# Paged decode attention, output projection and routing in one stage, with twelve page chunks moved behind the prompt attention

## What was changed

The two stages become one block. The 34 decode units no longer take a slot each: the 32 prompt slots and the one behind them take 22 of them (two a tile for three tiles, three a tile for five, and one), and the other 12 are done in the steps of the first six tiles of the mix, two a step; step six drains the last of them. w_out is loaded during the last prompt tile, the router's and the shared expert's weights behind the last prompt head. Buffers of the two stages share memory, psS serves attention scores, the head output and the shared expert's output in turn, and the slot table is filled with its default entries at the stage's start. In a step TensorE now does tile t's transposes, router and shared gate first, then the head output of tile t+1, then the shared expert's output. The decode tile's attention output goes from s_om to the head output without passing through memory. The buffers of the expert weights are declared in the expert stage.

```diff
+    per_tile = (2, 2, 2, 3, 3, 3, 3, 3)
+    slot_units = []
+    for n in per_tile:
+        first = sum(per_tile[:len(slot_units) // H])
+        slot_units += [first, None, first + 1, first + 2 if n == 3 else None]
+    slot_units += [sum(per_tile)]
+    lead = slot_units[-1] + 1
+    mix_units = [(lead + 2 * t, lead + 2 * t + 1) if lead + 2 * t < NU + 2 else (None, None) for t in range(NT)]
+
...
+                def load_mix(t):
+                    u = t % 2
+                    n = KD if t < TP else H
+                    sp.dma_start(oT[:, u, 0:n], d["oT"][t, :, 0:n]).then_inc(m_tile_in[u], 16)
+                    sp.dma_start(x[:, u], d["x"][t]).then_inc(m_tile_in[u], 16)
+
...
+                    if k == N - H:
+                        sp.wait_ge(p_qrT, TP)
+                        sp.wait_ge(c_qrT, TP)
+                        sp.wait_ge(lat_stored[0], 32 * (NT // 2 + 1))
+                        sp.wait_ge(lat_stored[1], 32 * (NT // 2))
+                        sp.dma_start(w_out[:], d["w_out"]).then_inc(w_out_in, 16)
+                    if k == N - 1:
+                        sp.wait_ge(scored, N)
+                        load_mix(0)
+                        sp.dma_start(g_bc[:], d["g_ffn"].partition_broadcast(P)).then_inc(m_in, 16)
+                    if k == N:
+                        sp.wait_ge(turned, N)
+                        sp.dma_start(w_r[:], d["w_router"]).then_inc(m_w_in, 16)
+                        sp.wait_ge(o_done, N)
+                        sp.dma_start(w_sh[:], d["w_sh"]).then_inc(m_w_in, 16)
+                        sp.dma_start(w_dn[:], d["w_sh_down"]).then_inc(m_w_in, 16)
+                        load_mix(1)
+
+                for t in range(NT):
+                    u, (va, vb) = t % 2, mix_units[t]
+                    more_k(va)
+                    if t + 2 < NT:
+                        sp.wait_ge(m_rooted, t + 1)
+                        load_mix(t + 2)
+                    sp.wait_ge(n_ready, t + 1)
+                    sp.dma_start(d["n2"][t], n2[:, u]).then_inc(n_stored[u], 16)
+                    more_v(va)
...
+                    more_k(vb)
+                    more_v(vb)
+                    sp.wait_ge(m_acc_ready, t + 1)
+                    sp.dma_start(d["acc"][t], hh[:, u]).then_inc(acc_stored[u], 16)
...
+                for t in range(NT):
+                    va, vb = mix_units[t]
+                    more_k(va)
+                    if t:
+                        scatter(t - 1)
+                    if t == TP - 1:
+                        pool.wait_ge(h_done, TP)
+                        pool.memset(zeros[:], 0.0).then_inc(zeros_ready, 1)
+                    more_v(va)
+                    more_k(vb)
+                    more_v(vb)
+                scatter(TP)
+                pool.wait_ge(table_stored[0], 128 * (TP // 2 + 1))
...
+                def mix(t):
+                    u = t % 2
+                    pe.wait_ge(m_tile_in[u], 32 * (t // 2) + 32)
+                    if t == 0:
+                        pe.wait_ge(w_out_in, 16)
+                        pe.wait_ge(p_ready, N)
+                    if t >= 2:
+                        pe.wait_ge(m_acc_ready, t - 1)
+                    if t == 1:
+                        pe.wait_ge(h_ready, 1)
+                    if t == TP:
+                        pe.wait_ge(so_out, G)
+                    for a in range(2):
...
+                    i.then_inc(h_done, 1)
+
+                def turn_n(t):
+                    pe.wait_ge(n_ready, t + 1)
+                    if t == 0:
+                        pe.wait_ge(pt_low, N)
+                        pe.wait_ge(pt_high, high(N - 1))
+                    else:
+                        pe.wait_ge(hT_ready, t)
+                    for k in range(KD):
+                        i = pe.transpose(psT[:, k], n2[:, t % 2, k * P:(k + 1) * P], ident[:])
+                    i.then_inc(n_turned, 1)
+
+                def route(t):
+                    pe.wait_ge(nT_ready, t + 1)
+                    if t == 0:
+                        pe.wait_ge(m_w_in, 16 * 3)
+                        pe.wait_ge(c_qrT, TP)
+                    else:
+                        pe.wait_ge(slots_ready, t)
+                    for k in range(KD):
+                        i = pe.matmul(psR[:, 0:E], nT[:, k], w_r[:, k], start=(k == 0), stop=(k == KD - 1))
+                    i.then_inc(routed, 1)
+
+                def shared_in(t):
+                    if t == 0:
+                        pe.wait_ge(o_out, N)
+                    else:
+                        pe.wait_ge(hs_ready, t)
+                    for k in range(KD):
+                        i = pe.matmul(psG, nT[:, k], w_sh[:, k], start=(k == 0), stop=(k == KD - 1))
+                    i.then_inc(gated, 1)
+
...
+                def shared_out(t):
+                    pe.wait_ge(hT_ready, t + 1)
+                    pe.wait_ge(h_ready, min(t + 2, NT))
+                    for a in range(2):
+                        for k in range(2):
+                            i = pe.matmul(psS[:, 512 * a:512 * a + 512], hT[:, k], w_dn[:, k, 512 * a:512 * a + 512],
+                                          start=(k == 0), stop=(k == 1))
+                    i.then_inc(shared_done, 1)
+
...
+                mix(0)
+                for t in range(NT):
+                    va, vb = mix_units[t]
+                    unit_scores(va)
+                    turn_n(t)
+                    unit_turns(va)
+                    route(t)
+                    unit_weighs(va)
+                    shared_in(t)
+                    unit_scores(vb)
+                    if t + 1 < NT:
+                        mix(t + 1)
+                    unit_turns(vb)
+                    turn_hs(t)
+                    unit_weighs(vb)
+                    shared_out(t)
+                    rank(t)
...
+                front(0)
+                for t in range(NT):
+                    va, vb = mix_units[t]
+                    unit_exp(va)
+                    more_k(va)
+                    act.wait_ge(n_turned, t + 1)
+                    if t == 0:
+                        act.wait_ge(o_stored[1], 16 * TP // 2)
+                    act.copy(nT[:, 0:4], psT[:, 0:4])
+                    act.copy(nT[:, 4:8], psT[:, 4:8]).then_inc(nT_ready, 1)
+                    act.wait_ge(routed, t + 1)
+                    act.activation(scores_r[:], psR[:, 0:E], ACT.Sigmoid).then_inc(scores_ready, 1)
+                    more_v(va)
+                    act.wait_ge(gated, t + 1)
+                    act.activation(sg[:], psG[:, 0:DE], ACT.Silu).then_inc(silu_ready, 1)
+                    unit_exp(vb)
+                    more_k(vb)
+                    if t + 1 < NT:
+                        front(t + 1)
+                    act.wait_ge(hs_turned, t + 1)
+                    act.copy(hT[:], psT[:, 0:2]).then_inc(hT_ready, 1)
+                    more_v(vb)
 
...
+                residual(0)
+                norm_mix(0)
+                for t in range(NT):
+                    va, vb = mix_units[t]
+                    unit_max(va)
+                    unit_low(va)
+                    choose(t)
+                    unit_add(va)
+                    unit_max(vb)
+                    hidden(t)
+                    weights(t)
+                    if t + 1 < NT:
+                        residual(t + 1)
+                    unit_low(vb)
+                    if t + 1 < NT:
+                        norm_mix(t + 1)
+                    unit_add(vb)
+                    shared(t)
+                    slots(t)
+                    if t == TP - 1:
+                        turn_places()
                 dve.drain()
```

More of the change, by code:

```diff
@@ L1087, in phase_attention @@
     NC = NPAGE // PC
+    NQ = SLOTS // P
+    FAR = 1e30
     HT = H * ST
@@ L1106, in unit, with part @@
         return c // NC * UN + c % NC
+    kept = d["kept"] = ExitStack()
+    ck = Ctx(nc, kept)
+    ident = d["sb_ident"] = ck.sb("kept_ident", [P, P])
+    order = d["sb_order"] = ck.sb("kept_order", [P, E + 1], I32)
+    perm = d["sb_perm"] = ck.sb("kept_perm", [E, E])
+    extra = d["extra"] = nc.dram_tensor("scratch_extra", (P, 4), I32).ap()
     with ExitStack() as st, Semaphores(nc) as s:
         c = Ctx(nc, st)
-        ident = c.sb("at_ident", [P, P])
+        early = c.sb("at_early", [P, 8960])
+        prompt = c.sb("at_prompt", [P, 16896])
+        small = c.sb("at_small", [P, 784])
+        def part(area, at, *shape):
+            n = int(np.prod(shape))
+            ap = area[:, at:at + n]
+            if len(shape) == 2:
+                return ap.rearrange("p (a b) -> p a b", a=shape[0])
+            if len(shape) == 4:
+                return ap.rearrange("p (a b c e) -> p a b c e", a=shape[0], b=shape[1], c=shape[2])
+            if len(shape) == 3:
+                return ap.rearrange("p (a b c) -> p a b c", a=shape[0], b=shape[1])
+            return ap
+        w_uq = part(early, 0, 2, H * W)
+        w_uk = part(early, 1536, H, R)
```

(144 more changed lines are left out.)

592 lines of the change are left out of this document (225 added, 367 removed).

## The program it belongs to

```python
o_lat = attend(q_lat, q_rope, ckv, krope)          # prompt: causal; decode: 64 cached pages of 128 keys each per sequence
o_mla = jnp.einsum('bthr,rhv->bthv', o_lat, lw['mla_w_uv']).reshape(b, t, MLA_V_W)
h = h + jnp.concatenate([o_gdn, o_mla], axis=-1) @ lw['w_out']
h = h + moe_ffn(rmsnorm(h, lw['g_ffn']), lw['w_router'], lw['router_bias'], ...)
# moe_ffn: sigmoid scores over 64 experts, 4 of 8 groups, then 8 experts a token,
# routed experts plus one shared expert (swiglu, 256 wide)
```

## Baseline

| | |
|---|---|
| median of 3 runs | 2895.8 us (2894.0 to 2901.9) |
| profiled execution: its own time | 2897.9 us |
| span in the profile | 2896.0 us |
| TensorE busy | 2481.0 us (86%) |
| VectorE busy | 806.8 us (28%) |
| ScalarE busy | 605.3 us (21%) |
| GpSimd busy | 736.5 us (25%) |
| mean granted TensorE clock | 0.927 |

### One profiled run, no edit

The page is one execution under the profiler, slowest core; times in us unless marked ns, Lnnn a source line. Parts: engine busy times, 40 slices in busy tenths (PEclk is TensorE's granted clock), DMA queues, the critical chain, the costliest instruction groups (busy, mean ns, idle before and its releaser), DMA issues. The chain is left out here.

```text
span 2896.0 us, 43054 instructions
## 1 busy us (share of the span) xinstructions
PE 2481.0 (86%) x15383; PEld 1800.4 (62%) x15383; DVE 806.8 (28%) x2521; ACT 605.3 (21%) x1261; POOL 736.5 (25%) x724
## 2 busy tenths in 40 slices
PE   6999999987366778785799859999999999999697
PEld 5888888877233344443344437777777777777243
DVE  2655555431222233322223331111111111111122
ACT  2233333230021122111122201111111111111233
POOL 0222222221244444441032222222322222222000
PEclk9999999985588899998899969999999999999799
DMA  5000000010688888886321159999999999999111
GB/s 197 13 12 16 16 16 16 9 43 8 214 261 267 285 268 269 269 279 219 118 72 58 58 169 301 295 316 301 294 303 304 310 292 292 310 306 299 42 65 47
DMA packets 339614, 523.44 MB, mean 181 GB/s; under 512 B 34626, under 2 KB 273410, under 8 KB 338564
## 3 DMA queue, kind: packets, MB, share of 16 engines
q1 hardware_dynamic: 279380, 381.30, 39.9%
q0 software_dynamic: 41648, 121.28, 16.2%
q10 hardware_dynamic: 18432, 18.88, 2.0%
HBM read 451.65 MB, written 69.71 MB: 180 GB/s over the span
## 5 line engine op out<-in xcount | busy, mean ns | idle before, releaser
L2539 PE MATMUL p_pG<-p_xT,kept_wg 128*128 128x128 f32 (+2 forms) x2080 | 289.8, 298 | 0.0
L2539 PE MATMUL p_pU<-p_xT,kept_wu 128*128 128x128 f32 (+2 forms) x2080 | 287.5, 296 | 0.0
L2539 PEld LDWEIGHTS p_pG<-p_xT,kept_wg 128*128 128x128 f32 x2080 | 281.4, 192 | 0.4 <-issue 0.4
L2539 PEld LDWEIGHTS p_pU<-p_xT,kept_wu 128*128 128x128 f32 x2080 | 280.6, 191 | 0.0
L2547 PE MATMUL p_pY<-kept_wd,p_hT 128*128 128x512 f32 x520 | 240.5, 605 | 18.5 <-DVE p_hT L2760 17.7
L2513 POOL DMA_INDIRECT p_xg<-scratch_n,p_rows x105 | 100.0, 952 | 456.3 <-DVE p_rows L2739 224.1
L2720 ACT ACTIVATE p_y<-p_pY,p_w_a 128x1024 f32<-128x1024 f32 x65 | 72.4, 1114 | 539.0 <-PE p_pY L2547 523.9
L1353 POOL DMA_INDIRECT at_kt<-in_cacheT,at_rows x128 | 121.4, 949 | 214.4 <-PE at_ssS L1528 151.5
L2760 DVE TENSOR_TENSOR p_hT<-p_sg,p_pU 128x384 f32<-128x384 f32 (+2 forms) x65 | 31.1, 479 | 512.1 <-PE p_pU L2539 512.1
L1523 PE MATMUL at_ssS<-at_kt,at_qg 128*32 128x512 f32 x512 | 82.8, 774 | 105.5 <-issue 105.5
L2547 PEld LDWEIGHTS p_pY<-kept_wd,p_hT 128*128 128x128 f32 x520 | 93.4, 189 | 122.3 <-issue 94.0
(11 more groups left out here) (486 smaller groups left out, 3733.5 us busy)
## 6 DMA issues: line engine op xcount, KB each, us to landing
kept_wg<-in_w_gate SPq DMA_DIRECT2D x65, 1024.0 KB
kept_wu<-in_w_up SPq DMA_DIRECT2D x65, 1024.0 KB
kept_wd<-in_w_down SPq DMA_DIRECT2D x65, 1024.0 KB
at_kt<-in_cacheT SPq DMA_DIRECT2D x320, 160.0 KB
at_vt<-in_cache SPq DMA_DIRECT2D x320, 128.0 KB
at_kt<-in_cacheT ACTq DMA_DIRECT2D x64, 160.0 KB
p_x<-in_x SPq DMA_DIRECT2D x18, 512.0 KB, 5.1
at_vt<-in_cache ACTq DMA_DIRECT2D x64, 128.0 KB
```

The source lines that it names most:

```text
L2539: i = pe.matmul(ps[:, m, 0:n], w[:, u, k, m * P:(m + 1) * P], xT[:, u, k, 0:n], start=(k == 0), stop=(k == KD - 1))
```

## Measured

The kernel now needs 2.2% less time.

The changed kernel takes 2834.8 us, median of 8 runs (2821.9 to 2839.9), beside 2896.8 us for the kernel before in as many runs: a ratio of 0.978, 95% interval 0.9762 to 0.9798. It is faster by 62 us. The profiled execution took 2845.4 us, the longest of the changed kernel's runs and 10.6 us above their median, with a span of 2843.5 us, 52.5 us under the 2896.0 us of before.

What follows compares the result with a forecast made beforehand. Page loads bound the slot loop and TensorE the mix; loop -155, boundary -30, mix steps +98, draining and bare steps +12 give -75, some 5 us more from the clock: 2895.8 - 80 = 2816 us, range 2765 to 2862.

Steps and rivals of the forecast that it cites:

- The loop: Attention's slot loop: with loads of 22 of 34 units left in it, it takes 400 us, 155 us less.
- the boundary: Between the attention and mix stages: 15 us for 45 us with TensorE nearly idle, 30 us less.
- The mix: Mix stage: six steps with units take 98 us more, the draining step 6 us and two bare ones 6 us more.
- a step with two units: Mix steps: 47 us for 30.7 us, with TensorE's work and loads both at 40 to 44 us, plus new waits.
- the draining step: Mix step that finishes the last moved unit: 6 us more.
- The added products: Decode products moved into the mix: some 6.5 us a chunk with the turns, 13 us a step.
- a bare step: Mix steps without decode units: the two of them add 6 us together.
- The router waits: Mix steps: new waits, as a tile's slots lose the head output they hid behind; counted within the 47 us a step.
- The clock: Whole kernel: a higher granted clock at denser work gives some 5 us back.

## Review

### Why the prediction was right in direction, and what it mis-sized

**The main cause.** Before, the decode units' page loads bounded the attention loop (84% DMA share, TensorE 75% busy), and the mix behind it was bounded by TensorE at a DMA share of 0.19. The change moves 12 of 34 units across. With those units alone put back into the loop the kernel took 1.0158 of the time before, against 0.978 with them moved: 109 us. With the old order inside the mix step, the same pair reads 1.0039 and 0.9656: 111 us. So the gain is the moved units, with either order inside the step. In the traces of the second pair they take 176 us off the time to the first head output and put 74 us on the mix stage; in those of the first pair 188.5 us and 69.8 us, of which 15 us are the slower chip of the one run. What pays is TensorE's wait for page loads: it idled 105.5 us ahead of the decode scores before, 2.6 us in the changed kernel, and 108.2 us with the units back in the loop and all else as before but the single stage. The loop's window shrank by 158 us, from 555 to 397 us: 80 us of TensorE's work moved along with the units and came back in the mix, and 78 us are idle time that is gone, less than 103 us, since other waits of the loop grew.

**Three parts.** Taken one after another, in shares of the time before, the single stage alone is +0.0039, the new order inside the step +0.0119 and the moved units -0.0378. Their sum is the measured -0.022 by construction. The check is that the last two come out alike the other way round: the moved units first, -0.0383, then the order, +0.0124. So the order inside the mix step gives back 34 to 36 us. The ratios come from several chips, each to the kernel before on its own.

**The loop and the boundary, forecast as -155 and -30 us: right.** The first head output comes 194 us earlier, against 185 us forecast: the loop ends 162 us earlier, and TensorE's idle time ahead of the first head output fell from 34.5 to 2.8 us. But the missing boundary does not pay by itself. A kernel with one stage and all else as before started the mix only 20.5 us earlier, took 30 us longer in it and was slower as a whole, by 0.4%. Here the single stage is what lets the units move.

**The mix, forecast as +110 us: the step that was mis-sized.** The prediction took 47 us for a step with two units, 6 us more for the draining step and 3 us more for each of the two bare ones. Measured were 48 to 56 us for the five steps with two chunks, 43 us for the sixth, 41 us for the draining step and 40 us for the bare one against 30.7 us before, and 142 us for the stage. The added products, forecast at 13 us a step or 78 us for six, were sized about right: the units cost the stage 70 to 74 us when nothing else differs. Whether page loads bound a part of those steps, at a DMA share of 0.68 to 0.81 in those with two chunks, was not tested. What was mis-sized is the price of the step itself, taken as 3 us a bare step. It is 9 us in a kernel with no units in the mix at all: 39.8 us a step with the changed order, 34.3 us with the order of before, 30.7 us in the kernel before. So 5.5 us are the order's, and 3.6 us the single stage's with its shared bank. Over the nine tiles of that kernel it is 72 us, half of the 142 us.

**Where those microseconds are.** Two waits of TensorE in a step. The router waits 3.0 to 4.5 us, since VectorE's slots, and in a step with units the softmax behind them, no longer have a head output of 14 us to hide behind; this the prediction named and undersized. In the kernel before it was at most 1.2 us in eight of the nine steps. The shared expert's last product waits 2.4 and 4.2 us for hT, its transposed input that ScalarE copies, in the draining and the bare step and about 0.5 us in those with two units, since ScalarE now does the next tile's square, table load and root first; this wait stands in no term of the prediction. With that one copy moved ahead the kernel took 0.9743 for 0.978, and the draining and the bare step 38 and 34 us for 41 and 40, so that the bare step was as short as with all orders put back (34.3 us). With TensorE's order put back and the units in the mix it took 0.9665, 33 us less. Most of this is in the steps with units: from the second transposes of a tile to the seventh the changed kernel needs 257 us, and with TensorE's order put back 231 us. Without units in the mix that order gave nothing (1.0182 for 1.0158): the router's wait fell to 1.2 us, hT's rose to 4.9 us, and the step stayed at 41 us.

**The clock, forecast as 5 us gained: wrong sign in the mix.** The granted clock rose in the loop, from 0.90 to 0.93, and fell in the mix stage from 0.97 to 0.88. With one stage, the orders as before and no units in the mix it was 0.93, and with the changed order and no units 0.88. So half of the fall goes with the single stage and half with the order and its waits, and none of it with the decode products. A step of the kernel before beside the bare step of the changed kernel, with the same 88 products, and two stretches of the latter:

```profile
1516.60:1547.40 30.80, 28.18 (x88) 13.88 (x87) 10.45 (x52) 7.34 (x11) 8.16 (x11) 1.00 0.22 68
...
1566.70:1607.10 40.40, 32.87 (x88) 16.35 (x88) 10.70 (x53) 7.23 (x11) 9.09 (x11) 0.87 0.20 78
1567.80:1571.10 3.30, 0.00 (x0) 0.00 (x0) 2.82 (x22) 2.36 (x3) 0.02 (x1) 1.00 0.77 302
1572.00:1578.50 6.50, 6.50 (x16) 3.92 (x16) 2.73 (x20) 1.51 (x2) 4.42 (x6) 0.50 0.01 1
```

TensorE idles 3.3 us ahead of the router, and soon behind it the granted clock is 0.50, the lower level, for 6.5 us in which TensorE is never idle. Of the 9.6 us by which this step is longer, 4.7 us are longer products and 4.9 us idle time. The Trainium skill, TensorE: Matmul & The Clock Gate, HAM oscillation, describes a kernel whose matmul bursts are parted by waits and which falls back to the lower clock again and again, at a cost of half the throttled time. By that rule a mean of 0.87 over 40.4 us, 10.5 us at 1.2 GHz, would cost 5.3 us, an estimate from the page's rule; the products took 4.7 us more.

**The sum.** -194 + 142 = -52 us between the marks, against -185 + 110 - 5 = -80 us forecast; by the medians of eight runs it is -62 us, as the profiled execution was the longest of its kernel. The 9 us by which the loop did better than forecast covered a part of the 32 us by which the mix did worse.

### What to carry to other kernels

Work moved from a stage that its loads bound into one that an engine bounds can pay even where that engine has little idle time: twelve units cost 70 to 74 us there and freed 176 us or more. When a step is reordered, write down for every engine what stands ahead of the value that TensorE waits for next; one copy behind a square, a table load and a root held TensorE for 2 to 4 us in a step without new decode scores here. And what one engine's order is worth depends on what else stands in the step: TensorE's order put back gave 33 us with the units in the mix and nothing without them, where the wait only moved from the router to hT.

### What was not expected of the hardware

In three steps with two chunks, with the new order of TensorE, the products of the second unit's rope keys came at intervals of 1.4 us, though 0.38 us long, with nothing that they waited for (timeline of the changed kernel):

```profile
1339.78 0.40 PE L1751 MATMUL at_ssS<-at_kt,at_qz 128*32 128x256 f32 x1 [0.34 <-issue]
...
1341.16 0.38 PE L1751 MATMUL at_ssS<-at_kt,at_qz 128*32 128x256 f32 x1 [0.99 <-issue]
...
1342.56 0.38 PE L1751 MATMUL at_ssS<-at_kt,at_qz 128*32 128x256 f32 x1 [1.02 <-issue]
```

In the microseconds around them SyncE needed 12.0 us to issue ten loads of vt, where ten loads of kt had taken 4.5 us, and the DMA engines were busy. The sum is 8.8 us over the mix steps. With ScalarE's copy moved it was there as well (9.1 us). With TensorE's order put back these products had no such gaps, but products of the decode values and of the shared gate had some, of 0.3 to 0.8 us. What holds the instructions back was not found out. It is part of the difference between the steps of 48 us and those of 54 to 56 us.

The same kernel before took 2915.0 us on one chip and 2895.6 to 2897.6 us on others, 0.6 to 0.7% apart, so each run was set against the kernel before on its own chip.
